# A layer with two mixers and a routed expert FFN: the V sum moved to the end of each TensorE slot

## The diff under test

The call of `sum_set` moves from the front of a slot of TensorE's program, behind `n2_rows`, to its end, behind weight turning, routing and mixing. Only slots whose number is a multiple of four have a sum; in those, what stood behind it now stands before it. No other engine's program changes, nor does any wait, buffer or instruction.

```diff
--- before.py
+++ after.py
@@ -1651,8 +1651,6 @@
                         n2_rows(1)
                     if n == 0 and 2 <= T <= LAST:
                         n2_rows(T)
-                    if o % SET == 0 and 0 <= v < SETS:
-                        sum_set(v)
                     if o == 2 and 0 <= I - WEIGH < HEADS:
                         turn_weights(I - WEIGH)
                     if 0 <= I - ROUTE < HEADS:
@@ -1662,6 +1660,8 @@
                             turn_idx(I - ROUTE)
                     if T < LAST:
                         mixing(T + 1, n)
+                    if o % SET == 0 and 0 <= v < SETS:
+                        sum_set(v)
                     if T == 0 and n in FOLDS_AFTER:
                         fold(*FOLDS_AFTER[n])
```

## The computation

```python
def peer_ffn(n, w_query, sub_keys, expert_u, expert_v):
    ...
        q = (xt @ w_query).reshape(T, Hh, 2, PEER_HALF)
        s = jnp.einsum('thpc,pnc->thpn', q, sub_keys).astype(jnp.float32)
        sv, si = lax.top_k(s, K)
        cand = (sv[:, :, 0, :, None] + sv[:, :, 1, None, :]).reshape(T, Hh, K * K)
        cidx = (si[:, :, 0, :, None] * N_KEYS + si[:, :, 1, None, :]).reshape(T, Hh, K * K)
        fv, fi = lax.top_k(cand, K)
        eidx = jnp.take_along_axis(cidx, fi, axis=-1)
        g = jax.nn.softmax(fv, axis=-1)
        ue = expert_u[eidx]
        ve = expert_v[eidx]
        act = jax.nn.gelu(jnp.einsum('td,thkd->thk', xt, ue).astype(jnp.float32), approximate=False)
        return jnp.einsum('thk,thkd->td', (g * act).astype(xt.dtype), ve)

def reference(x, meta, ...):
    ...
        ym = mlstm_mixer(u, vm, o_pre, i_pre, f_pre, ...)
        ys = stick_breaking_mixer(qs, ks_, vs, sb_norm_g[l], valid)
        h = h + jnp.concatenate([ym, ys], axis=-1) @ w_out[l]
        n = rmsnorm(h, norm_ffn_g[l])
        h = h + peer_ffn(n, w_query[l], sub_keys[l], expert_u[l], expert_v[l])
    return rmsnorm(h[:, LEAD:], norm_final_g)
```

## The kernel as it stood

| | |
|---|---|
| time, median of 3 runs | 3450.95 us (3449.95 to 3456.92) |
| profiled execution, its own time | 3452.84 us |
| its span in the profile | 3451.1 us |
| busy share: PE / VectorE / ScalarE / GpSimd | 61% / 64% / 17% / 56% |
| gathers (the software queue) | 1073.87 MB, 78.8% of the DMA engines' span |
| mean granted TensorE clock | 0.766 of full speed |

### One profiled run, no edit

One profiled execution on the slowest core, in us unless ns is written; L12 is line 12 of the kernel. 1 busy time (PEld: TensorE's weight loads), 2 busy tenths in 40 slices (PEclk: granted clock), 3 DMA queues, 4 the chain that ended last, 5 costly groups with the idle time before them and its releaser, 6 DMA issues.

```text
span 3451.1 us, 32420 instructions
## 1 busy us (share of the span) xinstructions
PE 2119.9 (61%) x10710; PEld 1117.8 (32%) x10710; DVE 2202.7 (64%) x5450; ACT 603.6 (17%) x1238; POOL 1944.7 (56%) x2079
## 2 busy tenths in 40 slices
PE   7999956555466545664575457645774577544443
PEld 6767754322132213321242124212431244111110
DVE  2333323766677667776776677767776777667663
ACT  1010013211022102211231123111321133101000
POOL 0000000566766676667676767666666666777775
PEclk9999968677677767876787768867886788766666
DMA  5111051799999999999999999999999999999998
GB/s 197 49 49 36 25 189 37 266 387 408 409 382 408 408 409 369 407 395 409 390 407 404 409 386 408 407 409 382 376 405 406 409 383 389 398 409 406 407 402 321
DMA packets 342724, 1169.34 MB, mean 339 GB/s; under 512 B 37124, under 2 KB 51108, under 8 KB 341544
## 3 DMA queue, kind: packets, MB, share of 16 engines
q0 software_dynamic: 294912, 1073.87, 78.8%
q1 hardware_dynamic: 47656, 93.56, 7.4%
HBM read 1145.25 MB, written 22.04 MB: 338 GB/s over the span
## 4 chain that ended last, share of the span: by engine, by line
PE 31%; DMA 29%; POOL 15%; DVE 14%; issue 9%; ACT 3%; SPq 0%; POOLq 0%; DVEq 0%; ACTq 0%
PE bank L1351 19%; DMA work<-expert_u,chosen 15%; DMA work<-expert_v,idx_v 13%; PE acc L1351 8%; POOL work L574 7%; POOL work L587 7%; DVE work L1251 6%; PE xs L1351 4%; DVE work L879 1%; DVE work L887 1%; DVE cand L879 1%; DVE rest L1154 1%; ACT work L734 1%; ACT work L731 0%; ACT work L738 0%
## 5 line engine op out<-in xcount | busy, mean ns | idle before, releaser
L1251 DVE CUSTOM_DVE_ANT_0 work<-work,xs 128x1024 f32<-128x1024 f32 x1024 | 1244.3, 1220 | 633.4 <-DMA work<-expert_u,chosen 595.5
L574 POOL DMA_INDIRECT work<-expert_u,chosen x1024 | 970.6, 948 | 1014.1 <-DVE chosen L887 597.4
L1351 PE MATMUL acc<-work,lw 128*32 128x512 f32 x4096 | 774.0, 895 | 796.0 <-DMA work<-expert_v,idx_v 776.4
L587 POOL DMA_INDIRECT work<-expert_v,idx_v x1024 | 968.4, 946 | 475.0 <-issue 302.5
L1351 PEld LDWEIGHTS acc<-work,lw 128*32 128x32 f32 x4096 | 141.7, 141 | 1190.8 <-DMA work<-expert_v,idx_v 647.1
L1351 PE MATMUL bank<-weights,work 128*128 128x512 f32 x672 | 294.9, 596 | 1.3 <-issue 1.3
L1351 PE MATMUL bank<-weights,n2T 128*128 128x256 f32 x1024 | 257.8, 408 | 0.4 <-ACT idx_v L606 0.4
L1351 PEld LDWEIGHTS bank<-weights,n2T 128*128 128x128 f32 x1024 | 204.5, 206 | 118.1 <-issue 90.3
L1351 PE MATMUL bank<-work 128*128 128x64 f32 (+3 forms) x1608 | 202.3, 294 | 36.4 <-DVEq L1179 17.1
L1351 PEld LDWEIGHTS bank<-work 128*128 128x128 f32 (+1 forms) x1608 | 188.3, 202 | 81.7 <-issue 59.7
L1351 PEld LDWEIGHTS bank<-weights,work 128*128 128x128 f32 x672 | 127.0, 191 | 158.2 <-issue 157.9
(11 more groups left out here) (197 smaller groups left out, 2090.0 us busy)
## 6 DMA issues: line engine op xcount, KB each, us to landing
work<-kv_dram SPq DMA_DIRECT2D x88, 256.0 KB, 6.5
work<-expert_u,chosen POOLq DMA_INDIRECT x1024, 8.9
work<-expert_v,idx_v POOLq DMA_INDIRECT x1024
weights<-w_in SPq DMA_DIRECT2D x6, 2048.0 KB, 16.6
mix_dram<-work SPq DMA_DIRECT2D x8, 1024.0 KB, 4.0
weights<-w_queryT SPq DMA_DIRECT2D x4, 2048.0 KB, 17.1
work<-xT SPq DMA_DIRECT2D x9, 512.0 KB, 6.8
kv_dram<-work SPq DMA_DIRECT2D x9, 512.0 KB, 5.8
```

The costliest lines, as they stand in the source:

```text
L574: pool.indirect_dma_start(out=ring_u[:, s, :], out_offset=None, in_=expert_u, in_offset=bass.IndirectOffsetOnAxis(ap=chosen[T % 2][:, h * ...
L587: pool.indirect_dma_start(out=ring_v[:, n % 2 * SET + c, :], out_offset=None, in_=expert_v, in_offset=bass.IndirectOffsetOnAxis(ap=idx_v[T ...
L1251: nc.vector.tensor_tensor_reduce(s, s, xs[:, :, :].rearrange("p a b -> p (a b)"), 1.0, 0.0, ALU.mult, ALU.add, dots[:, col:col + 1]).then_ ...
L1351: return nc.tensor.matmul(out_, lhsT, rhs, start=start, stop=stop, skip_group_check=True)
```

## Forecast, written ahead of the run

The prediction took the stream of expert rows to bound the kernel from 640 us on. Later sums +40 us and VectorE's shorter waits about -15 us gave net +25 us, 3476 us, 8 times in 10 between 3435 and 3525.

## On the chip

Run time went up by 2.0%.

The kernel with the sum last takes 3526.74 us against 3457.07 us for the kernel before in the same comparison: ratio 1.0205, 95% interval 1.0193 to 1.0217 (ratios here are those of the comparison, and can differ a little from the quotient of two medians). It is 70 us slower; the profiled spans, 3521.8 and 3451.1 us, differ by 70.7 us.

The account below looks back on a forecast made before the run.

Parts of the forecast that it names:

- The direction and the way: Slower, chance 0.58: sums behind mixing pieces come 3 to 7 us later, holding the next V gathers and so U gathers.
- the scores product costs little ahead of the sum: Where TensorE only waits for V rows, scores fill that wait, which costs nothing and gives little.
- the size of the later sums: TensorE's mixing waits of 54.9 us, with the pieces perhaps 80 us; half passes the filled DMA queue, +40 us.
- the +25 us of the prediction: Whole kernel: net of +40 us for later sums and about -15 us for VectorE's shorter waits, giving 3476 us.
- the credit of 15 us: VectorE waits 41.0 us for mixing pieces; at most a third is won back on the path, about -15 us.
- The strongest way to the other side: First slots of a tile: nearly all VectorE's 41 us cut, DMA queue hides later sums, about 3420 us; faster 0.24.

## Looking back

### Why the prediction named the right cause and got the size wrong

The main cause of the 70 us: 34 of the 256 sums of V rows (each frees half of the ring that the V gathers fill) stand, after the change, behind a mixing piece that needs something from VectorE. With the change made everywhere but in these slots, the kernel took 3464.96 us against 3455.59 for the kernel before, ratio 1.0029, so about 60 of the 70 us hang on them. With mixing put ahead of the sum in these slots alone it took 3524.39 us, ratio 1.0202. With that done only where the piece is the attention product with neg_tri, 22 of the 34, it took 3510.49 us against 3457.69.

The direction and the way were right. The prediction said that a late sum holds the V ring, and through GpSimd's order the U gathers as well. GpSimd's idle time before V gathers rose from 475.0 to 620.6 us, that before U gathers fell from 1014.1 to 942.4, and the net 73.9 us, less 3.2 us of shorter busy time, is what the span grew by.

That the scores product costs little ahead of the sum was nearly right: with routing alone ahead the kernel was 12 us slower (ratio 1.0042).

The step that failed is the size of the later sums. The prediction took the 54.9 us that TensorE's mixing waited for VectorE before, added the pieces' own time to about 80 us, let half of it through, and came to +40. Added up from TensorE's timelines, the mixing pieces in the 34 slots waited 23.9 us before and 157.8 us after, and the pieces themselves took 143.5 us after (the whole run), where the prediction had allowed some 25. So about 301 us of TensorE's time stand ahead of these sums and not 80. Of that about 60 us, a fifth, came through as lost time, less than the half that was allowed. The two errors pull opposite ways; the first is the larger, and the +25 us of the prediction became 70.

The wait was mis-sized because a wait that stands behind a sum shows only what the sum left of it. One attention product had no wait of its own before, behind a sum that had waited 8.18 us and run for 3.64, and waited 14.12 us once it stood ahead of that sum. In 25 of the 34 slots the piece waits after the change (in the other nine the scores product of the same slot comes first, and no wait is left). Before, the sums in these 25 slots ran for 69.3 us and had themselves waited 43.5 us for V rows; with the 23.9 us left behind them that is 136.7 us, against the 157.8 measured once the sum was gone from in front. What makes up the other 21 us is open. Over all mixing pieces, 900 to 3400 us, these kinds of wait (those for VectorE of the attention products and of the mLSTM products of slot 8, and 13.5 us in slot 16, the first attention block, that the profile names no releaser for) came to 138.3 + 41.1 + 13.5 = 192.9 us, where they had been 54.9 + 12.7 = 67.6.

Putting a wait for VectorE ahead of the 34 sums, with no matmul, cost 51.6 us, so a wait alone does hold the gathers. It is no bound for the wait's part in the change: there nine of the sums had a wait that the change doesn't give them, the mixing pieces came later too, and the other 25 waited less (115 us against 158). How the loss divides between the wait and the pieces' own time (6.3 us from 2488.80 to 2495.12 in one attention piece) stays open.

The Trainium skill (Trainium Architecture — The Big Picture, Inside one NeuronCore) says that every engine has its own instruction stream and that engines meet only through semaphores. This case agrees: a wait put ahead of the sums with no matmul added held them for 150.8 us in all between 900 and 3400 us, until VectorE was done.

The second step that failed is the credit of 15 us, a third of the 41.0 us that VectorE had waited for mixing. That wait did fall, by 25.5 us, more than the third that was allowed. No gain is seen from it: VectorE's wait for U rows rose by 79.9 us, from 534.8 to 614.7 us. VectorE's dots do free the U buffers, and GpSimd waited 91.3 us less for them, but 125.2 us longer for the sums that free V buffers. No run shows by itself what the credit was worth.

The strongest way to the other side, 3420 us, supposed that VectorE's waits would nearly go and that the gathers' queue would hide the later sums. The first came in part (15.5 us were left), the second did not. In one tile's mixing stretch the DMA engines moved 358 GB/s instead of 379, and behind it 404 against 406, so nothing of the loss was caught up.

### What to carry to other kernels

On an in-order engine, put the step that frees a ring buffer ahead of pieces that wait for another engine, even if those pieces are short and the engine has idle time: what counts is when the buffer comes free. A wait read from the rows behind a step is only the part which that step didn't cover; before moving the step, add its own duration and its own wait back (136.7 us here by that rule, 157.8 measured, where the rows alone showed 23.9). And count the time of the pieces too: here it was nearly as much as the waits. Time saved on an engine gains nothing where the rows that it works on come later: here VectorE's 25.5 us went into a wait for U rows that grew by 79.9.

### What the runs showed of the hardware

The stream has next to no way to catch up. In the kernel after, GpSimd's gathers begin 1.24 us apart when nothing holds them (2442.07, 2443.31, 2444.55, 2445.79 in its timeline):

```profile
2442.07 0.94 POOL L587 DMA_INDIRECT work<-expert_v,idx_v  x1 [3.16 <-PE acc L1351]
2443.31 0.94 POOL L574 DMA_INDIRECT work<-expert_u,chosen  x1 [0.30 <-issue]
2444.55 0.94 POOL L587 DMA_INDIRECT work<-expert_v,idx_v  x1 [0.30 <-issue]
2445.79 0.94 POOL L574 DMA_INDIRECT work<-expert_u,chosen  x1 [0.30 <-issue]
```

A gather is 1073.87 MB / 2048 = 0.524 MB, which at the 409 GB/s of the best slices takes 1.28 us. Issue is only 3% faster than transfer, so by this estimate a stall of 4 us needs about 100 gathers to be made up in the queue. In the timeline shown, the next long wait for a sum comes 25 us after the first, 16 gathers later.

In the kernel after, the profile's page gives 8.8 us (median) from issue to landing of a U gather. The Trainium skill (DMA: Bandwidth & Descriptors, Anatomy of one DMA — SWDGE (gpsimd) path) fits one DMA of this path at about 2.0 us plus bytes over 436 GB/s, an estimate of 3.2 us here. The nearest row is the first U gather of the kernel after, issued at 603.76 us with no gather ahead of it: it landed 4.2 us after its start, 1 us more than the estimate. The next one was issued 1.46 us behind it; no run shows a gather wholly alone.
